# An encoder layer: x loaded in the first block, and the prompt's expert rows dealt anew to the heads of the sample's attention

### What is the reference?

```python
mod = silu(c) @ w_mod + b_mod            # shift1, scale1, gate1, shift2, scale2, gate2, per request
h = x * (1 + scale1) + shift1
qA, kA, vA, qB, kB, vB = split(h @ w_in) # partial rotary on q, k
oA = dilated_attention(qA, kA, vA)       # 8 heads, ("wide" heads in the kernel, all keys masked)
oB = banded_attention(qB, kB, vB, sink)  # 8 heads, radius 128 ("narrow": three blocks of 128 keys)
mix = concat(rms(oA), rms(oB)) @ w_out
x = LN1(alpha * x + (1 + gate1) * mix)
h = x * (1 + scale2) + shift2
# PEER: 8 heads, product keys, top 16 of 128 * 128 experts for every row
wgt = softmax(best_scores) * gelu(expert_down[idx] . h)
x = LN2(alpha * x + (1 + gate2) * sum(wgt * expert_up[idx]))
```

### What does the change do?

x and the rotary table of the prompt's two tiles are loaded in the first block, behind the weights, into buffers that outlive it; the stores of zeros move into the second block, behind the loads of the weights. In the sample's attention the 12 rows of a group are dealt to eight heads as 1, 1, 1, 1, 2, 2, 2, 2 (narrow) and 1, 1, 1, 2, 1, 2, 2, 2 (wide), where both were 1, 2, 1, 2, 1, 2, 1, 2. At head 8 the second half of the mix is read after the denominator and the dots, where it was read right after the mask.

```diff
 # first block, SyncE
-            sp.wait_ge(zeroed, 1)
-            for slot in (0, 3, 4, 13):
-                sp.dma_start(io["kb"][slot], zeros[:]).then_inc(stored, 16)
-                sp.dma_start(io["vb"][slot], zeros[:]).then_inc(stored, 16)
-            sp.wait_ge(stored, 16 * 8)
+            for b in range(2):
+                sp.dma_start(keep["xt"][b][:], io["x_t"][b]).then_inc(keep["x_loaded"][b], 16)
+                sp.dma_start(keep["trig"][b][:], io["trig"][b]).then_inc(keep["x_loaded"][b], 16)
...
 # projection, SyncE
-            pairs(sp, emit)
-            if not side:
+            if side:
+                pairs(sp, emit)
+            else:
...
                 for v in range(EARLY, VECS):
                     load_w_mod(sp, io, keep, v)
+                for slot in (0, 3, 4, 13):
+                    sp.dma_start(io["kb"][slot], keep["zeros"][:]).then_inc(mod_stored, 16)
+                    sp.dma_start(io["vb"][slot], keep["zeros"][:]).then_inc(mod_stored, 16)
...
 # attention
+        DEAL = (1, 1, 1, 1, 2, 2, 2, 2), (1, 1, 1, 2, 1, 2, 2, 2)
...
         def rows_of(h):
 
-            return range(h % 8 * ATT_CHUNK // 8, (h % 8 + 1) * ATT_CHUNK // 8)
+            deal, k = DEAL[h // 8], h % 8
+            return range(sum(deal[:k]), sum(deal[:k + 1]))
...
 # attention, VectorE
                     mask(i, h)
-                    if not first and h == READ_AT[1]:
-                        read_mix(i - 1, 1)
                     if not (first and h < 1):
                         denominator(*before(i, h, 1))
...
                         for k in rows_of(h):
                             side_rows.dot_row(dve, h // 8, i, k)
+                    if not first and h == READ_AT[1]:
+                        read_mix(i - 1, 1)
```

More of the change, by code:

```diff
@@ L139, in modulation @@
         sig = sb("sig", [P, 2 * DC])
-        zeros = sb("zeros", [P, P])
         cols = ctx.enter_context(nc.psum_tensor("cols", [P, 4, P], F32))
@@ L146, in modulation @@
         cols_done = sem("m_cols_done")
-        zeroed, bias_zeroed = sem("m_zeroed"), sem("m_bias_zeroed")
-        stored = sem("m_stored")
+        bias_zeroed = sem("m_bias_zeroed")
         block = ctx.enter_context(nc.Block())
@@ L178, in _ @@
             nc.vector.memset(keep["mod_bias"][:], 0.0).then_inc(bias_zeroed, 1)
-            nc.vector.memset(zeros[:], 0.0).then_inc(zeroed, 1)
+            chain(nc.vector.memset(keep["zeros"][:], 0.0))
             chain(nc.vector.memset(keep["silu"][:], 0.0))
@@ L347, in sem @@
             return ctx.enter_context(nc.semaphore(f"p{seq}_{name}"))
-        xt = [sb(f"xt{b}", [P, DC, P]) for b in range(2)]
+        xt = [sb(f"xt{b}", [P, DC, P]) for b in range(2)] if side else keep["xt"]
         h1t = [sb(f"h1t{b}", [P, DC, P]) for b in range(2)]
         proj = [sb(f"proj{b}", [P, INW]) for b in range(2)]
-        trig = [sb(f"trig{b}", [P, 2 * HALF]) for b in range(2)]
+        trig = [sb(f"trig{b}", [P, 2 * HALF]) for b in range(2)] if side else keep["trig"]
         rot_c = sb("rot_c", [P, 16, 2, HALF])
@@ L361, in projection @@
         tr = [ctx.enter_context(nc.psum_tensor(f"p{seq}_tr{c}", [P, 4, P], F32)) for c in range(2)]
-        x_loaded = [sem(f"x{b}") for b in range(2)]
+        x_loaded = [sem(f"x{b}") for b in range(2)] if side else keep["x_loaded"]
         h1_ready = sem("h1_ready")
@@ L395, in emit @@
                 sp.dma_start(trig[b][:], io["trig"][i * 2 + b + tile0]).then_inc(x_loaded[b], 16)
-                if side and b == 0 and isinstance(i, int) and i == 0:
+                if b == 0 and isinstance(i, int) and i == 0:
                     for p in range(2):
@@ L414, in _ @@
                         keep["mod"][g * STRIP:g * STRIP + 2, EARLY:, :]).then_inc(mod_stored, 16)
-                sp.wait_ge(mod_stored, 16 * STRIPS)
+                sp.wait_ge(mod_stored, 16 * (STRIPS + 8))
         if side:
@@ L703, in tiled @@
             body(tiles - 1, False, True)
+        DEAL = (1, 1, 1, 1, 2, 2, 2, 2), (1, 1, 1, 2, 1, 2, 2, 2)
+        assert all(sum(d) == ATT_CHUNK for d in DEAL)
         def rows_of(h):
-            return range(h % 8 * ATT_CHUNK // 8, (h % 8 + 1) * ATT_CHUNK // 8)
+            deal, k = DEAL[h // 8], h % 8
+            return range(sum(deal[:k]), sum(deal[:k + 1]))
         def chunk_before(i, h):
@@ L1749, in program @@
         keep["w_mod_in"] = [outer.enter_context(nc.semaphore(f"w_mod_in{b}")) for b in range(2)]
+        keep["x_loaded"] = [outer.enter_context(nc.semaphore(f"x_loaded{b}")) for b in range(2)]
         for n in ("down_in", "up_in"):
@@ L1760, in program @@
                 keep["w_in_b"] = sb("w_in_b", [P, DC, INW - 2048], first)
+                keep["xt"] = [sb(f"xt{b}", [P, DC, P], first) for b in range(2)]
+                keep["trig"] = [sb(f"trig{b}", [P, 2 * HALF], first) for b in range(2)]
+                keep["zeros"] = sb("zeros", [P, P], first)
                 keep["wm"] = [sb(f"wm{b}", [P, DC, D], first) for b in range(2)]
```

### What did one profiled run look like?

One profiled execution on the slowest core, in us unless ns is written; L12 is line 12 of the kernel. 1 busy time (PEld: TensorE's weight loads), 2 busy tenths in 40 slices (PEclk: granted clock), 3 DMA queues, 4 the chain that ended last, 5 costly groups with the idle time before them and its releaser, 6 DMA issues. The chain is left out here.

```text
span 4240.1 us, 36688 instructions
## 1 busy us (share of the span) xinstructions
PE 3338.7 (79%) x10454; PEld 1696.0 (40%) x10454; DVE 3044.0 (72%) x7036; ACT 799.8 (19%) x1604; POOL 2622.7 (62%) x2612
## 2 busy tenths in 40 slices
PE   6774995666676746888888888888888888888887
PEld 3453553444444433333333333333433333333333
DVE  1258676888888858777777777777777777777774
ACT  0331111444444421111101101011111101011100
POOL 0000465555555527777777777777777777777775
PEclk9887997888888878999999999999999999999998
DMA  8503788978778779999999999999999999999997
GB/s 340 218 27 124 251 309 313 342 276 285 282 281 287 286 273 384 420 419 415 419 416 415 419 413 416 410 413 417 413 419 412 419 419 410 415 414 414 414 407 318
DMA packets 429646, 1499.27 MB, mean 354 GB/s; under 512 B 47200, under 2 KB 67760, under 8 KB 427184
## 3 DMA queue, kind: packets, MB, share of 16 engines
q0 software_dynamic: 368640, 1342.34, 80.5%
q1 hardware_dynamic: 45432, 127.50, 7.9%
q10 hardware_dynamic: 15416, 27.58, 1.7%
HBM read 1463.91 MB, written 33.33 MB: 353 GB/s over the span
## 5 line engine op out<-in xcount | busy, mean ns | idle before, releaser
L1718 PE MATMUL e_acc<-e_up,e_diag 128*128 128x512 f32 x4096 | 1951.2, 622 | 330.4 <-DMA e_up<-in_up,e_idx 224.8
L1621 DVE CUSTOM_DVE_ANT_0 e_down<-e_down,e_h_ps 128x1024 f32<-128x1024 f32 x1024 | 1244.4, 1220 | 659.6 <-DMA e_down<-in_down,e_idx 657.4
L1718 PEld LDWEIGHTS e_acc<-e_up,e_diag 128*128 128x128 f32 x4096 | 761.9, 196 | 1480.4 <-issue 814.9
L1548 POOL DMA_INDIRECT e_down<-in_down,e_idx x1024 | 994.6, 971 | 369.9 <-issue 243.8
L1548 POOL DMA_INDIRECT e_up<-in_up,e_idx x1024 | 995.8, 972 | 336.1 <-issue 262.3
L284 POOL DMA_INDIRECT w_in_a<-in_up,a_idx_up x192 | 226.1, 1178 | 270.1 <-DVE sums L315 206.9
L575 PE MATMUL p_acc<-w_in_a,p_h1t 128*128 128x512 f32 x640 | 285.4, 605 | 50.5 <-DVEq L493 47.8
L1351 ACT ACTIVATE e_gate_e<-e_best,e_neg_b 128x16 f32<-128x16 f32 x64 | 19.7, 307 | 1460.8 <-DVEq L1404 1460.8
L1154 PE MATMUL a_turn<-ident_sb,a_prob 128*128 128x128 f32 x784 | 139.9, 316 | 175.4 <-ACT a_prob_t L831 152.5
L276 POOL DMA_INDIRECT w_in_a<-in_down,a_idx_down x192 | 219.5, 1143 | 74.1 <-issue 52.4
L315 DVE SCALAR_TENSOR_TENSOR sums<-w_in_a,a_wgt,sums 128x1024 f32<-128x1024 f32 x192 | 246.5, 1284 | 24.6 <-DMA w_in_a<-in_up,a_idx_up 14.6
(11 more groups left out here) (212 smaller groups left out, 3321.1 us busy)
## 6 DMA issues: line engine op xcount, KB each, us to landing
wm<-in_w_mod SPq DMA_DIRECT2D x6, 4096.0 KB, 21.7
w_in_a<-in_w_in SPq DMA_DIRECT2D x4, 4096.0 KB, 19.4
e_down<-in_down,e_idx POOLq DMA_INDIRECT x1024, 9.8
e_up<-in_up,e_idx POOLq DMA_INDIRECT x1024, 9.8
w_in_a<-in_w_query SPq DMA_DIRECT2D x1, 8192.0 KB, 25.8
p_xt<-in_x_t SPq DMA_DIRECT2D x10, 512.0 KB, 3.3
scratch_qt<-p_qk_t ACTq DMA_DIRECT2D x10, 512.0 KB, 3.3
a_q_t<-scratch_qt SPq DMA_DIRECT2D x20, 256.0 KB, 6.2
```

The lines of the kernel that those rows point to most:

```text
L1548: pool.indirect_dma_start(ring, None, table, bass.IndirectOffsetOnAxis(ap=index, axis=0)).then_inc(landed, 16)
L1621: nc.vector.tensor_tensor_reduce(row, row, h2_ps[:], 1.0, 0.0, ALU.mult, ALU.add, dots[n % 2][:, s:s + 1]).then_inc(dotted, 1)
L1718: mm = nc.tensor.matmul(acc[t % 2][:, c * 512:(c + 1) * 512], diag[n % 2][:, s, :], up[:, r % RING, c * 512:(c + 1) * 512], start=n % PH = ...
```

### How fast was the old version?

| | before |
|---|---|
| time, median of 3 runs | 4243.81 us (4243.44 to 4252.43) |
| profiled execution, its own time | 4241.94 us |
| its span | 4240.1 us |
| TensorE busy (PE) | 3338.7 us, 79% |
| VectorE busy (DVE) | 3044.0 us, 72% |
| GpSimd busy (POOL) | 2622.7 us, 62% |
| 900 to 1000 us (sample's attention) | VectorE 85.49, TensorE 68.67, ScalarE 46.23, GpSimd 59.00 us busy; DMA share 0.80 |
| a dot (L300), mean | 1218 ns |
| an add (L315), mean | 1284 ns |

### What did the forecast say?

Bounds: DMA engines full, then nearly idle awaiting x at the start; in the attention VectorE, 85% busy, with waits where TensorE has the output projection. 4243.8 - 6.5 (start) - 32 (attention) = 4205 us, range 4185 to 4229.

### Faster or slower?

New time over old: 0.9861, so faster.

The changed kernel took 4186.3 us (4185.56 to 4189.02) against 4245.18 us before: a ratio of 0.9861, 95% interval 0.9845 to 0.9876. That is 58.9 us less, where 38.8 us less was forecast; the time lies 1.3 us inside the low end of the range.

A forecast was written before the change was run, and what follows sets the result against it.

The forecast's parts named there:

- 4.5 us a tile: Sample's attention: net gain expected per tile from the new deal and later read, over seven tiles -32 us.
- by one row: Sample's attention: the merge that feeds TensorE was to come earlier by one row (dot 1.22 us, add 1.28 us).
- Not all of the 8.7 us back: Attention tile: VectorE's 8.7 us of waits only partly won, as ScalarE's squares and TensorE's wide-head leftovers become the next wait.
- The later read of the mix: Attention, head 8: reading the mix behind the dot hides about 1.5 of VectorE's 3.04 us wait.
- The start: Kernel start: x asked for in the first block, everything after follows, about -6.5 us.
- Both terms: Kernel start: projection begins 4 us sooner, and TensorE's 2.65 us wait for the rest of w_in goes.
- The risk that was named: Attention: VectorE waits for scores in short heads 0 to 3, up rows outrun their ring; 3 us more a tile, about 4258 us.

### Why was the prediction right, and where it was too small?

The forecast was 4205 us, range 4185 to 4229: 6.5 us less by an earlier start, 32 us less by the attention. The direction, the places and the order of size held; the time, 4186.3 us, came out 18.7 us under the forecast and 1.3 us inside the range.

**The main cause of the outcome is the deal of the narrow heads**, 1, 1, 1, 1, 2, 2, 2, 2 rows instead of 1, 2, 1, 2, 1, 2, 1, 2. Put alone into the kernel before, it brought 4200.17 us, 44.8 of the 58.9 us. It takes two rows, 2.5 us each, out of the chain that leads to TensorE's output projection, and gives VectorE that work while the projection runs. VectorE's waits for TensorE, over 560 us of the sample's attention, went from 52.3 to 7.9 us in the changed kernel.

**The step that was mis-sized** is the forecast's 4.5 us a tile for the attention, 32 us in all. A tile became 7.4 us shorter (100.5 to 93.1 us). The forecast said that the merge, VectorE's scaling of the previous tile's heads at head 2, feeds TensorE and comes sooner "by one row". But the turn of the merged rows, TensorE's first step towards the projection, has a second wait: it writes the buffer from which ScalarE must first copy head 3's probabilities, and that copy stands behind head 4's exponentials and so behind head 4's mask on VectorE. Every row of heads 0 to 3 lies ahead of that mask, and the deal takes two of them away, not one: from head 0's mask to the turn it was 24.5 us before and 20.2 us after, the mean of seven tiles. In every tile of five kernels the turn begins 1.96 to 2.06 us behind the start of head 4's mask, and 8.0 to 14.3 us behind that of the merge.

Three more deals bear this out. With a row moved from head 1 to head 3, so that only the merge comes sooner, the kernel took 4250.77 us, no gain. With head 3's two rows moved to heads 4 and 6 and the merge left where it was, it took 4203.68 us, 41.5 us less. And with the narrow deal of the changed kernel turned round, twos first, it took 4266.88 us, slower than before the change. What stays open is how the gain divides between the earlier start of the projection, the two more rows of VectorE's work under it, and TensorE's clock: the deals move all three together. The matmuls of five tiles took 345.6 us before, 338.2 us with head 3's rows moved and 332.2 us in the changed kernel.

**"Not all of the 8.7 us back"**: the forecast counted 8.7 us of VectorE's waits in a tile (3.42 before head 6's mask, 3.04 before the second half of the mix, 2.25 for a late gather at head 0) and took about half as won. That was right in kind and too cautious in size. ScalarE's squares did become a new wait, 0.99 us before the merge, and its root one of 0.43 us before the layer norm; but the waits before head 6's mask and before both halves of the mix went to nothing, and the late gather at head 0 cost 1.46 us.

**The later read of the mix**, its second half read behind head 8's dot, was sized about rightly: 1.5 us a tile forecast, and 12.9 us less with this alone, 1.8 us a tile (1.2 to 2.7 by the interval). Beside the new deal it has less to hide, since the deal alone leaves at most 0.6 us of that wait.

**The wide deal**, to which the forecast gave nothing of its own, brought nothing: 4245.65 us against 4245.0.

**The start**, x loaded in the first block instead of the second, was forecast at 6.5 us: TensorE 4 us sooner, and a wait of 2.65 us for the rest of w_in gone. Alone it brought 8.6 us (3 to 11 by the interval). Both terms held: the projection began 4.2 us sooner, and the wait went. (The rest of w_in was asked for 11.5 us sooner and not 7, which changed nothing: TensorE needed it at about 55 us and it had landed by 52.) What was left out is the clock: behind that wait TensorE ran 16 matmuls in 8.80 us in the kernel before, and without it the same work takes about 7.0. This is not a fixed price. Of five traced kernels that load x in the second block and wait 2.65 to 3.97 us there, three took 8.80 us behind it and two 7.10 and 7.11. The first 32 matmuls took 15.5 to 16.9 us with either start, so the 1 us by which they were shorter in the changed kernel is not put down to the change.

**The risk that was named**, short heads that wait for scores and a ring of rows run dry, did not come: over the 560 us all waits for scores together are 7.9 us where they were 27.7, and those for rows of `up` 7.9 us where they were 11.0. Those for rows of `down` rose, from 2.1 to 4.7 us.

**The expert stage** kept its length, 2582 us, so nothing was given back behind the attention. The Trainium skill, "Perfetto Trace Analysis", section "Optimization Strategy", advises to find the gaps of the busiest engine, what blocks there, and how to let that dependency start sooner. The trace agrees: VectorE, 85% busy in a tile before, is 91% busy after (85.63 of 93.8 us), with the same work.

### What carries over to other kernels?

Where a busy engine does work that may be placed freely, put it under the stretch in which the other engine is the late one, and take it out of the chain that starts that stretch; here 2.5 us moved twice a tile were worth 6.4 us a tile. To find that chain, follow the late engine's own instruction back through its releasers, over every engine, and count what stands ahead of the last of them. The step that seems to feed it (here the merge) need not be the one that arrives last; here it was the release of a buffer. In this kernel, with the DMA engines full, the order of two loads that are both needed changed which of them was waited for and not the time that the runs can tell; closing a gap in which the engines idled is what gained.

### What did the runs show of the hardware?

A wait of TensorE can cost more than its length, if its clock falls with it. At one place of the projection, the same 16 matmuls of 128x512 took 7.10 to 7.11 us behind waits of 0.28, 0.79, 2.94 and 3.00 us, 8.80 us behind waits of 2.65, 3.75 and 3.97 us, and 9.88 us behind one of 9.26 us, each in another version of the kernel. So near 3 us the length of the wait alone did not decide; what did, these runs do not show. Behind the longest the granted clock was at 0.50 of full speed until 70 us, and at 0.99 from there on. The matmuls themselves show the two levels, in the kernel before (ns, shortest, median, longest):

```profile
L575 PE MATMUL p_acc<-w_in_a,p_h1t x128: 592/592/1193, 43.6 to 123.0; 128*128 128x512 f32 x128
```

The Trainium skill, "TensorE: Matmul & The Clock Gate", Part 1, states that the clock has two levels, 1.2 and 2.4 GHz, and that the lower one is what an idle array falls back to. The trace agrees: 1193 ns is twice 592 ns, and the fall came within the wait of 9.26 us (granted clock 0.95 from 58 to 60 us, 0.50 from 60 us on). Behind the waits of 2.65, 3.75 and 3.97 us it came at the end of the wait or up to 1.3 us later, an estimate from the granted clock of stages of 1 us.

Within a tile of attention the clock differed as well: it was 0.67 between the merge and head 6 before (1004.7 to 1026.2 us) and 0.81 after (982.0 to 1000.1 us), and the turn of the merged rows took 1.97 us before and 1.09 us after. The kernel with head 3's rows moved still had 1.93 to 1.97 us there in six of seven tiles and gained 41.5 us, so this gain did not need the faster turn. How much of the whole gain is the clock's was not parted.
